# Layer 1's attention: values of two query heads in one 256-column matmul, transposed probabilities in a ring of four

**Profiler page.** The page is one execution under the profiler, slowest core; times in us unless marked ns, Lnnn a source line. Parts: engine busy times, 40 slices in busy tenths (PEclk is TensorE's granted clock), DMA queues, the critical chain, the costliest instruction groups (busy, mean ns, idle before and its releaser), DMA issues.

```text
span 2827.4 us, 34082 instructions
## 1 busy us (share of the span) xinstructions
PE 2624.5 (93%) x13494; PEld 1337.7 (47%) x13494; DVE 1061.6 (38%) x2449; ACT 551.8 (20%) x1145; POOL 242.8 (9%) x348
## 2 busy tenths in 40 slices
PE   6999999999989799999999699899999899999991
PEld 3444456556745443433333244477755444444440
DVE  3322327107736632122122462477756411111115
ACT  2201111117711100000000130388711000000002
POOL 0010200003011100000000000000011100000002
PEclk8999999999999899999999899999999899999996
DMA  9573110205060299999999520300031799999995
GB/s 366 215 258 92 35 41 23 71 0 117 2 233 30 96 327 400 403 373 400 385 366 371 225 75 0 67 2 2 3 143 46 277 403 403 403 403 403 403 406 204
DMA packets 224457, 598.76 MB, mean 212 GB/s; under 512 B 17480, under 2 KB 20768, under 8 KB 215720
## 3 DMA queue, kind: packets, MB, share of 16 engines
q1 hardware_dynamic: 210184, 545.15, 52.6%
q0 software_dynamic: 14112, 51.39, 4.6%
HBM read 554.45 MB, written 42.31 MB: 211 GB/s over the span
## 4 chain that ended last, share of the span: by engine, by line
PE 80%; DMA 10%; SPq 4%; DVE 4%; issue 2%; ACT 0%; POOL 0%; POOLq 0%; DVEq 0%; ACTq 0%
PE PS L1749 28%; PE PS L886 23%; PE PS L1416 7%; DMA ar<-in_expert_w_gu_dram 7%; PE PS L1236 4%; PE PS L1248 4%; PE PS L1259 4%; SPq L1741 3%; PE PS L578 1%; PE PS L1754 1%; PE PS L1435 1%; DVE ar L2128 1%; PE PS L774 1%; PE PS L858 1%; PE PS L1062 1%
## 5 line engine op out<-in xcount | busy, mean ns | idle before, releaser
L1749 PE MATMUL PS<-ar 128*32 128x512 f32 (+2 forms) x4608 | 1047.0, 602 | 35.6 <-DMA ar<-in_expert_w_gu_dram 30.2
L1749 PEld LDWEIGHTS PS<-ar 128*32 128x32 f32 (+2 forms) x4608 | 388.7, 139 | 655.7 <-issue 647.6
L886 PE MATMUL PS<-ar 128*128 128x512 f32 (+1 forms) x1600 | 676.5, 579 | 0.0
L886 PEld LDWEIGHTS PS<-ar 128*128 128x128 f32 x1600 | 299.8, 191 | 332.2 <-issue 327.3
L1416 PE MATMUL PS<-ar 128*128 128x512 f32 x576 | 256.6, 599 | 0.6 <-DVEq L417 0.6
L1868 ACT ACTIVATE ar<-PS 128x512 f32<-128x512 f32 x49 | 29.3, 597 | 1095.5 <-PE PS L1749 1095.5
L1290 DVE CUSTOM_DVE_ANT_0 ar<-PS,ar 128x640 f32<-128x640 f32 (+2 forms) x208 | 158.0, 797 | 205.4 <-POOL ar L1206 133.5
L1416 PEld LDWEIGHTS PS<-ar 128*128 128x128 f32 x576 | 107.8, 192 | 124.2 <-issue 123.4
L1961 DVE TENSOR_TENSOR ar<-PS,ar 128x1024 f32<-128x1024 f32 x49 | 60.0, 1225 | 277.0 <-PE PS L1749 159.6
L1345 ACT ACTIVATE ar<-ar 128x641 f32<-128x641 f32 (+4 forms) x208 | 159.5, 772 | 0.8 <-DVE ar L1290 0.8
L1938 DVE TENSOR_TENSOR ar<-PS,ar 128x512 f32<-128x512 f32 x49 | 33.9, 692 | 324.3 <-PE PS L1749 324.3
(11 more groups left out here) (231 smaller groups left out, 1808.2 us busy)
## 6 DMA issues: line engine op xcount, KB each, us to landing
ar<-in_expert_w_gu_dram SPq DMA_DIRECT2D x128, 2048.0 KB, 20.3
ar<-in_expert_w_down_dram SPq DMA_DIRECT2D x64, 2048.0 KB, 18.3
ar<-in_ada_w_dram SPq DMA_DIRECT2D x24, 2048.0 KB, 13.4
ar<-yd SPq DMA_DIRECT2D x36, 512.0 KB, 6.7
ar<-in_ab_w_in_dram SPq DMA_DIRECT2D x7, 2048.0 KB, 9.4
h2d<-ar SPq DMA_DIRECT2D x18, 512.0 KB, 2.6
ar<-in_swa_w_in_dram SPq DMA_DIRECT2D x3, 2048.0 KB, 10.0
ar<-mod SPq DMA_DIRECT2D x3, 1536.0 KB, 8.1
```

The costliest lines, as they stand in the source:

```text
L886: mm = nc.tensor.matmul(out_, lhs, rhs, start=(k == 0), stop=(k == KC - 1))
L1749: mm = nc.tensor.matmul(out[at:to], lhsT[:, at:to], w[:, k, cols], start=start, stop=stop)
```

**Old kernel.**

| what | before |
|---|---|
| time, median of 3 runs (lowest to highest) | 2828.57 us (2826.87 to 2832.82) |
| the profiled execution's own time | 2829.3 us |
| its span | 2827.4 us |
| mean granted TensorE clock, whole span | 0.96 |
| TensorE busy, whole span | 2624.5 us (93%) |
| stretch 1900 to 1925 us (layer 1's attention): TensorE busy | 25.00 us of 25.00 |
| same stretch: VectorE busy | 19.57 us |
| same stretch: ScalarE busy | 19.86 us |
| same stretch: granted TensorE clock, DMA share | 1.00, 0.01 |

**Reference program.**

```python
def windowed_sink_attention(q, k, v, kc, vc, sink):
    ...
    def block(i):
        q_b = lax.dynamic_slice_in_dim(qg, i * SWA_BLOCK, SWA_BLOCK, axis=3)
        k_b = lax.dynamic_slice_in_dim(kp, i * SWA_BLOCK, band, axis=2)
        v_b = lax.dynamic_slice_in_dim(vp, i * SWA_BLOCK, band, axis=2)
        ...
        s = jnp.einsum('bkgqd,bkmd->bkgqm', q_b, k_b).astype(jnp.float32)
        s = jnp.where(valid, s, NEG_INF)
        s_ctx = jnp.einsum('bkgqd,bkmd->bkgqm', q_b, kct).astype(jnp.float32)
        p = jax.nn.softmax(jnp.concatenate([s, s_ctx, sink_col], axis=-1), axis=-1).astype(v.dtype)
        return (jnp.einsum('bkgqm,bkmd->bkgqd', p[..., :band], v_b)
                + jnp.einsum('bkgqm,bkmd->bkgqd', p[..., band:band + lc], vct))
```

**Modification.** In layer 1 the values of units 2g and 2g+1, two query heads with the same key-value heads, are multiplied together: each value block is the stationary operand once, and the moving operand has 2 x 128 columns from two buffers of transposed probabilities, a fixed stride apart. They are made in the even rounds from round 4 on, behind the transposes; odd rounds have scores and transposes alone. The transposed probabilities go to a ring of four buffers in place of two, one of six probability buffers moves to make room, and the copy of the results out of PSUM (`leave`) stands in even rounds. Layer 0 is as before.

```diff
-        xat = [[R(a + XW * i, XW) for i in range(6)] for a in (TR, 18432)]
-        ptb = [[R(a + 1280 * i, 1280) for i in range(2)] for a in (TR + 6 * XW, TR + 3200)]
+        xat = [[R(TR + XW * i, XW) for i in range(6)], [R(18432 + XW * i, XW) for i in range(5)] + [R(9472, XW)]]
+        ptb = [[R(TR + 6 * XW + 1280 * i, 1280) for i in range(2)], [R(a, 1280) for a in (TR + 3200, TR + 4480, 8192, 22272)]]
+        ptb_two = [ar[:, a:b].rearrange("p (u n) -> p u n", u=2) for a, b in ((TR + 3200, TR + 5760), (8192, 8192 + 2 * (22272 - 8192)))]
...
                 mm.then_inc(S(f"{n}_v"), 1)
+
+            def values_two(g):
+
+                pe.wait_ge(*done(f"{n}_pt", 4 * g + 4))
+                if g >= 1:
+                    pe.wait_ge(*done(f"{n}_o", g))
+                halves = us[2 * g]["halves"]
+                m = len(halves[0]["vs"])
+                for c in range(m):
+                    for a, half in enumerate(halves):
+                        at = turned_at(a, half["n"]) + c * P
+                        mm = nc.tensor.matmul(PS[64 * a:64 * a + 64, 7, 0:256], half["vs"][c], ptb_two[g % 2][:, :, at:at + P],
+                                              start=(c == 0), stop=(c == m - 1))
+                mm.then_inc(S(f"{n}_v"), 1)
             if layer == 0:
                 pe.wait_ge(*done("nv_in", 16 * (XT + 1)))
-            for i in range(len(us) + 3):
+            for i in range(len(us) + 3 + layer):
                 if i < len(us):
                     scores(i)
                 if 2 <= i < len(us) + 2:
                     turn(i - 2)
-                if i >= 3:
+                if i >= 3 and layer == 0:
                     values(i - 3)
+                elif i >= 4 and i % 2 == 0:
+                    values_two((i - 4) // 2)
...
-                dve.wait_ge(*done(f"{n}_v", 2 * g + 2))
+                dve.wait_ge(*done(f"{n}_v", 2 * g + 2 if layer == 0 else g + 1))
...
-            for i in range(len(us) + 4):
-                if i >= 5 and i % 2:
-                    leave((i - 5) // 2)
+            for i in range(len(us) + 5):
+                if i >= 5 + layer and (i + layer) % 2:
+                    leave((i - 5 - layer) // 2)
...
-                    if i >= 2 and part == 0:
-                        act.wait_ge(*done(f"{n}_v", i - 1))
-                    nc.scalar.activation(ptb[layer][i % 2][:, at:at + w], turned_cols(at, w), ACT.Copy).then_inc(S(f"{n}_pt"), 1)
+                    ring = len(ptb[layer])
+                    if i >= ring and part == 0:
+                        act.wait_ge(*done(f"{n}_v", i - 1 if layer == 0 else i // 2 - 1))
+                    nc.scalar.activation(ptb[layer][i % ring][:, at:at + w], turned_cols(at, w), ACT.Copy).then_inc(S(f"{n}_pt"), 1)
```

**After the run.** Change in run time: +0.61%.

The changed kernel takes 2845.27 us (median of 6 runs, 2841.94 to 2850.23), the kernel before 2828.13 us in the same set (6 runs). The ratio is 1.0061, with a 95% interval of 1.0052 to 1.0071: 17 us slower, between 14.7 and 20.1.

What follows compares the result with a forecast made beforehand. TensorE, without idle time in layer 1's attention, was taken as the bound; short and long rounds of 3.24 and 4.82 us make 8.06 against 7.54, losing 0.52 per pair, about 16 us over 32 pairs: 2844 us, range 2831 to 2851.

Steps and rivals of the forecast that it cites:

- That the short round waits for VectorE's reading: Layer 1's attention: 2.52 us of TensorE work must wait for VectorE's reading, 3.09 us after the scores began, plus release.
- The release after the reading: Layer 1's short round: from VectorE's reading to the next scores, estimated at 0.15 us, making the round 3.24 us.
- a little less: Layer 1's eight pairs with 512 keys: each loses a little less than the 0.52 us per pair.
- What the values gain: Layer 1's value matmuls: twice the columns with one overhead take about 2.3 us for two units, gaining about 0.2 us.
- The 0.106 us for 128 columns: Layer 1's value matmuls: cost of 128 columns, taken from 0.423 us for a 512-column matmul.
- That ring and moved buffers bring nothing: Layer 1's larger ring of transposed probabilities: gives ScalarE slack that it didn't lack.
- The sum: Layer 1's attention: 0.52 us lost per pair over 32 pairs, about 16 us, all on the path.
- The other side: Layer 1's short round: quick release and more overhead saved cover the stall, leaving the 6 us gain, 2823 us; faster 0.09.

**Why the prediction was right.**

**The main cause.** The change puts the values of two units into every second round and leaves the round between with 2.52 us of TensorE's work. But the next scores can't be written until VectorE has read the last ones, 3.09 us after those began, because there is one set of score banks. TensorE waits there thirty times, mostly 0.56 us, 16.5 us in all. The proof is in two kernels, run beside the kernel before at 2830.83 us: with the same wide matmuls spread over both rounds the time was 2830.62 us (ratio to before 0.9995, 0.9985 to 1.0006), and with VectorE reading only 256 columns of each half, but the placement as changed, 2827.28 us (0.9988, 0.9979 to 0.9998), with no wait left in the short rounds.

**That the short round waits for VectorE's reading: right.** The prediction took 0.68 us of slack behind the reading from the kernel before and said that the short round would use it up and more. The trace shows it: the reading ends 3.09 us after the scores began, and the next scores start 3.15 us after them.

**The release after the reading: mis-sized.** The time from the end of the reading to the next scores was put at 0.15 us as an estimate and is 0.06. So the short round lasts 3.15 us and not 3.24, and the loss for two units is 0.45 us (7.98 against 7.53), not 0.52. For two units with 512 keys it is 0.42 us (6.64 from 2051.75 to 2058.39, against 6.22 from 2026.46 to 2032.68), "a little less" as forecast.

**What the values gain: right in size, 0.19 us for two units where 0.2 was forecast.** The prediction took it as one overhead, some 0.18 us, for twice the columns. It is one stage fewer, and nearly nothing of it is the width: two sets of 128 columns, one behind the other, take 2.34 us where the wide ones take 2.31. The overhead itself came out at about 0.16 us for each stage. The 0.106 us for 128 columns was a little low, as the row that it was taken from also counts matmuls of 256 columns; the traces show 0.109.

**That ring and moved buffers bring nothing: right.** With them alone, and one unit's values of 128 columns in every round as before, the kernel took 2829.09 us, ratio 0.9997 (0.9987 to 1.0006).

**What was left out of the sum: the end of the pipeline.** The last pair's transposes and its values wait 1.1 and 0.7 us, once, since no other values are left to fill the time. From the last scores to the output projection it is 10.51 us, and before it was 8.88.

**The sum: right within its range, and in part by luck.** The prediction said about 16 us. With the measured losses 32 pairs would give 24 x 0.45 + 8 x 0.42, which is 14.2 us. But only thirty short rounds hold up scores; the other two, at the ends of the pipeline, add no such wait: 24 x 0.45 + 6 x 0.42 is 13.3 us. From the first scores to the last the traces show 13.0 us more (245.95 against 232.99), and behind the last scores 1.6, so the attention got 14.6 us longer. Measured over the whole kernel it is 17.1 us, 14.7 to 20.1. The 14.6 us lie just under this interval, and no cause was shown for the 2.5 us above them. The kernel with the same placement and matmuls of 128 columns had an attention of 256.9 us, as long as the changed kernel's 256.5, and took 13.6 us more than the kernel before beside it (2844.43 against 2830.83 us; ratio 1.0050, 1.0034 to 1.0067), so its time shows no such rest. The forecast of 2844 us came within 1.3 us of the time because a release put too high and two pairs too many stood against the end of the pipeline and the 2.5 us, which it left out.

**The other side,** with a quick release and the stall covered, so that only the gain of the values is left, would have given 2823 us. It couldn't come: even with no release time at all the reading's 3.09 us exceed the 2.52 of the short round. With 256 columns read, where the reading does end first, the gain of 0.18 us for two units (7.35 against 7.53) appears and the attention gets 4.4 us shorter.

**What to carry to other kernels.**

When work is moved between rounds of a pipeline, check the shortest round against each serial chain through a single buffer, not the mean round against each engine's busy time: here TensorE, the busiest engine, was busy for 23.33 of 25.00 us after the change, and yet the time was lost. A stage that TensorE does while it would otherwise wait for a buffer is cover, and gathering such stages into fewer, larger ones takes that cover away. A change that brings bigger instructions and a new placement together is best tried as two, since here, for two units, the wider matmuls were worth 0.03 us and the placement made the short round 0.63 us longer (3.15 against 2.52).

**What the runs showed of the hardware.**

In these runs the fixed part of a value stage didn't change with the width or the number of its matmuls. With the wide matmuls spread over both rounds, stages of 8 and 12 instructions took 1.02 and 1.44 us from the start of the stage to the start of the next; in the changed kernel, stages of 20 took 2.31. That is about 0.215 us for each two instructions more (the two halves of the array side by side), and 0.15 to 0.16 us left over in each stage. With 128 columns, a stage of forty instructions (the placement kept, the two units one behind the other) took 2.34 us, and in the kernel before a stage of twenty took 1.25: 0.109 for each two, and 0.16 left over. Forty weight loads in place of twenty, for the same columns, cost 0.03 us (2.34 against 2.31), so the columns and not the loads set the pace here; the loads overlap with the matmuls. What was left over came once for each stage of one kind.

The Trainium skill, TensorEngine Tiling (Array Packing), section Tiling Modes, says that going from one tiling mode to another drains TensorE. The traces agree as far as they go: scores (64 rows), transposes (the full array) and values (64 columns) alternate here, and each value stage carries its 0.15 to 0.16 us however many matmuls it holds. No run here parts such a drain from other costs of changing the stage.
